# Recurrent mixer: one stage for inputs, turns and solved triangles, and both norms inside the scan

## The diff under test

Stages 1 to 5 above become one stage (`rwkv_inputs`, now with convolution, turns and solve), and stages 2 and 7 are taken apart: statistics and reciprocal roots in the new first stage, the rest inside the scan.

- The new stage has seven loads; `pairs` is replaced by `of_head` (128x8 per chunk) and `to_head` (8x512), so head sums stand in 8 partitions and the reciprocal is taken of 8x512 elements before a second matmul spreads it back to 128 partitions.
- Squares go from VectorE to ScalarE, the k factor too; one exponential of three is gone (alpha is made from the shifted running product), the scaling of the logarithm moves into the exponential's `scale`.
- TensorE turns the convolution's columns, value, alpha, beta and kappa, and makes the gate, in the PSUM tile `turn`; ScalarE copies all of them.
- The solve's products lie in PSUM in two rounds of 16 units. The 32x32 diagonal blocks are pulled out by ScalarE (blocks 2 and 3) and VectorE (blocks 0 and 1) into `spots`, with no mask; VectorE's 32x32 transposition spreads them to a triangle per partition, the 31 steps follow as before, a second transposition and four copies place them in `solved`. No DRAM is used.
- In the scan the spans move in consecutive iterations, and eight iterations are added behind the last unit. VectorE gets one to three further instructions in nearly every iteration: `norm_conv` in iterations 0 to 11, `set_norm` in 12 to 27, `norm` in the eight iterations behind each tile. ScalarE gets four Silu and four Sqrt. SyncE loads four gain tiles and the first piece of `w_out` behind the masks, the second piece behind the last unit.
- `project_rows` keeps its two weight buffers as two tensors instead of one; its instructions are the same.

```diff
@@ the new stage
             @block.tensor
+                turn_rows(0, conv)
                 pe.wait_ge(loaded, LOADS)
...
+                pe.wait_ge(squared, RC)
                 for c in range(RC):
+                    last = nc.tensor.matmul(sum_[:RW_HEADS], of_head[:, c], tmp[:, c], start=(c == 0), stop=(c == RC - 1))
+                last.then_inc(summed, 1)
...
+                pe.wait_ge(inverted, 1)
+                for c in range(RC):
+                    nc.tensor.matmul(acc[:, c], to_head[:, c], length[:], start=True, stop=True).then_inc(given, 1)
+                turn_rows(4, xm[:, V_AT:V_AT + RC])
...
+                pe.wait_ge(ready, 2)
+                for n in range(2):
+                    if n:
+                        pe.wait_ge(pulled, BLOCKS)
+                    for m in range(ROUND):
+                        t, c, h = RW_UNITS[n * ROUND + m]
...
+                        last = nc.tensor.matmul(pairs[:, m], o.alpha[f, c, tokens], o.beta[f, c, tokens], start=True, stop=True)
+                    last.then_inc(paired, 1)
+                turn_rows(12, o.alpha)
+                turn_rows(16, o.beta)
...
+        def pull(copy, n, blocks):
+            for part in parts(blocks):
+                copy(spots[part, :, n * ROUND:(n + 1) * ROUND].rearrange("p s u -> p u s"), pairs[part, :, part]).then_inc(pulled, 1)
+
+        def place(copy, blocks):
+            for part in parts(blocks):
+                copy(o.solved[part, :, part], spots[part].rearrange("p t u -> p u t")).then_inc(placed, 1)
...
             @block.vector
+                v.reciprocal(length[:], length[:]).then_inc(inverted, 1)
...
-                then(v.reciprocal(tmp, tmp))
...
+                then(v.transpose(by_row.rearrange("p t s -> p s t"), spots[:]))
...
+                v.transpose(spots[:], inverse.rearrange("p s t -> p t s")).then_inc(back, 1)
+                dve.wait_ge(back, 1)
+                dve.wait_ge(zeroed, 1)
+                place(v.tensor_copy, (0, 1))
@@ the scan
-    spans_at = {UNITS + 1 + k: SPANS - BLOCKS + k for k in range(BLOCKS)}
-    spans_at.update({(t + 1) * RW_HEADS + 1 + 2 * k: t * BLOCKS + k for t in range(TILES - 1) for k in range(BLOCKS)})
-    iterations = range(-2, UNITS + 1 + BLOCKS)
+    spans_at = {(t + 1) * RW_HEADS + 1 + k: t * BLOCKS + k for t in range(TILES) for k in range(BLOCKS)}
+    CONV_STEPS, SET_STEPS, NORM_STEPS = 3, 4, 8
+    norm_at = [(t + 1) * RW_HEADS + 1 + BLOCKS for t in range(TILES)]
+    iterations = range(-2, norm_at[-1] + NORM_STEPS)
...
+                for dst, src in ((conv_gain, "conv_gain"), (conv_shift, "conv_shift"), (gain, "rw_gain"), (shift, "rw_shift")):
+                    sp.dma_start(dst[:], a[src]).then_inc(gains_in, 16)
+                early.load(sp, (0,))
+                sp.wait_ge(state_done, UNITS)
+                early.load(sp, (1,))
...
+                    if 0 <= i < CONV_STEPS * TILES:
+                        norm_conv(i // CONV_STEPS, i % CONV_STEPS)
+                    elif 0 <= i - CONV_STEPS * TILES < SET_STEPS * TILES:
+                        set_norm((i - CONV_STEPS * TILES) // SET_STEPS, (i - CONV_STEPS * TILES) % SET_STEPS)
+                    for t in range(TILES):
+                        if 0 <= i - norm_at[t] < NORM_STEPS:
+                            norm(t, i - norm_at[t])
...
-    with Stage(nc, f"{name}_norm") as s:
```

More of the change, by code:

```diff
@@ L1744, in _ @@
                 mix(MIXED - 1)
-def conv_norm(nc, g, name, rows, g_dram, b_dram, y):
-    with Stage(nc, name) as s:
[L1750 to L1753, removed]
+RW_UNITS = [(t, c, h) for t in range(TILES) for h in range(2) for c in range(RC)]
@@ L1756, in _ @@
             def _(sp):
[L1757 to L1782, removed]
@@ L1785, in rwkv_inputs @@
[L1785 to L1811, removed]
-                    sp.dma_start(dst[:], a[src]).then_inc(loaded, 16)
[L1814 to L1836, removed]
@@ L1868, in _ @@
                 v = nc.vector
[L1869 to L1870 removed]
+                then = Chain(dve, s.sem("steps"))
                 dve.wait_ge(loaded, LOADS)
+                v.tensor_scalar(less[:], col[:, KA], -1.0, 1.0, ALU.mult, ALU.add).then_inc(less_done, 1)
                 for c in range(RC):
[L1873 to L1874 removed]
@@ L1893, in _ @@
-                dve.wait_ge(ready, RC)
-                then(v.tensor_tensor(o.kappa[:], k2[:], o.beta[:], ALU.mult))
-                then(v.tensor_tensor(o.beta[:], o.beta[:], tmp, ALU.mult))
-                then(v.tensor_tensor(o.rho[:], o.grown[:], xm[:, R_AT:R_AT + RC], ALU.mult))
-                then(v.tensor_copy(o.value[:], xm[:, V_AT:V_AT + RC]))
-def rwkv(nc, g, name, a, o, y, room, early_loads):
-    UNITS = TILES * RW_HEADS
-    units = [(t, c, h) for t in range(TILES) for h in range(2) for c in range(RC)]
+                    v.tensor_scalar(kk[:, c], key[:, c], col[:, KK, c:c + 1], None, ALU.mult).then_inc(times, 1)
@@ L1907, in rwkv @@
     flat = lambda buf: buf.rearrange("p a n -> p (a n)")
-    own = ExitStack()
-    rows = {x: room[:, j * TILES:(j + 1) * TILES] for j, x in enumerate(("alpha", "beta", "kappa", "value"))}
-    left = room[:, 4 * TILES:]
-    small = [left[:, 2 * j:2 * j + 2].rearrange("p a (s t) -> p (a s) t", t=SPAN) for j in range(2)]
-    cols_of = {"alpha": o.alpha, "beta": o.beta, "kappa": o.kappa, "value": o.value}
-    for x, buf in rows.items():
-        turn_cols(nc, g, f"{name}_turn_{x}", cols_of[x], RC, [buf[:, t] for t in range(TILES)])
```

418 lines of the change are left out of this document (241 added, 177 removed).

## What the kernel has to compute

```
u = conv31(u) + conv_b;  y_conv = silu(layer_norm(u, conv_ln_g, conv_ln_b))
decay = exp(-exp(w_log));  a = sigmoid(rw_a0 + ad @ rw_a2);  g = sigmoid(gd) @ rw_g2
kk = k * rw_kk / max(norm(k * rw_kk), 1e-12) per head;  k = k * (1 + (a - 1) * rw_ka)
S_t = S_{t-1} diag(w_t) - (S_{t-1} kk_t)(kk_t * a_t)^T + v_t k_t^T;  y_t = S_t r_t
y_rw = layer_norm(y_rw) per head * rw_lnx_g + rw_lnx_b
y_rw = (y_rw + sum(r * k * rw_rk) * v) * g
y1 = concat[y_conv, y_rw] @ w_out
```

## The kernel as it stood

| | |
|---|---|
| median of 3 runs | 3556.65 us |
| profiled execution, its own time | 3566.27 us |
| its span | 3564.5 us |
| PE, DVE, ACT, POOL busy over the whole span | 84%, 68%, 36%, 23% |
| from conv_turn's first instruction to the scan's first matmul | 1655.4 to 1813.1 us |
| scan | 1813.1 to 1996.0 us |
| norm stage, to hybrid_out's first matmul | 1996.0 to 2026.9 us |

### One profiled run, no edit

How to read it: one execution, slowest core, us unless ns; L and a number is a source line. 1 busy time by engine, 2 the same in 40 slices (tenths; PEclk the granted TensorE clock), 3 DMA queues, 4 the chain that set the end, 5 groups by cost and what they waited for, 6 DMA issues and landing times. The chain is left out here.

```text
span 3564.5 us, 45305 instructions
## 1 busy us (share of the span) xinstructions
PE 2990.1 (84%) x15491; PEld 2432.5 (68%) x15491; DVE 2441.1 (68%) x3977; ACT 1298.8 (36%) x2201; POOL 811.6 (23%) x603
## 2 busy tenths in 40 slices
PE   6889969995897799697369648788879999999995
PEld 2886756664776566455247447787868888888884
DVE  1667765646587656487644666788877777777778
ACT  1325425433563344223212213255443333333331
POOL 0001100220020003100012103467543333333331
PEclk9999979997998899798679879899989999999997
DMA  5781369965106799421000203334678888888884
GB/s 197 267 300 33 116 228 358 346 255 187 55 0 230 288 361 352 151 79 50 15 15 1 71 13 101 97 101 154 192 224 317 319 329 321 324 326 324 323 318 170
DMA packets 229669, 704.63 MB, mean 198 GB/s; under 512 B 29940, under 2 KB 108916, under 8 KB 210692
## 3 DMA queue, kind: packets, MB, share of 16 engines
q1 hardware_dynamic: 182568, 481.31, 37.6%
q0 software_dynamic: 46944, 221.27, 17.1%
HBM read 645.32 MB, written 57.18 MB: 197 GB/s over the span
## 5 line engine op out<-in xcount | busy, mean ns | idle before, releaser
L456 PE MATMUL peer_chunks_low<-peer_chunks_down_hi,peer_chunks_bent_hi 128*128 128x512 f32 x768 | 299.7, 390 | 2.5 <-DVE peer_chunks_bent_lo L2911 2.5
L458 PE MATMUL peer_chunks_low<-peer_chunks_down_hi,peer_chunks_bent_lo 128*128 128x512 f32 x768 | 300.8, 392 | 0.0
L457 PE MATMUL peer_chunks_low<-peer_chunks_down_lo,peer_chunks_bent_hi 128*128 128x512 f32 x768 | 300.7, 391 | 0.0
L2785 POOL DMA_INDIRECT peer_chunks_got_up<-in_peer_u_rows,peer_rows_at x128 | 197.3, 1541 | 273.8 <-DVE peer_chunks_got_up L2915 249.4
L456 PE MATMUL peer_chunks_risen<-peer_h_hi,peer_chunks_up_hi 128*128 128x384 f32 x640 | 216.0, 338 | 4.0 <-DVE peer_chunks_up_lo L2892 4.0
L458 PE MATMUL peer_chunks_risen<-peer_h_hi,peer_chunks_up_lo 128*128 128x384 f32 x640 | 215.8, 337 | 0.0
L457 PE MATMUL peer_chunks_risen<-peer_h_lo,peer_chunks_up_hi 128*128 128x384 f32 x640 | 215.4, 337 | 0.0
L2791 POOL DMA_INDIRECT peer_chunks_got_down<-in_peer_v,peer_rows_at x128 | 131.3, 1025 | 293.5 <-DVE mod L2927 287.1
L2896 DVE TENSOR_TENSOR peer_chunks_down_lo<-hT,peer_chunks_down_hi 128x1024 fp32r<-128x1024 f32 x128 | 156.3, 1221 | 19.0 <-ACT peer_chunks_down_hi L2850 11.3
L2927 DVE SCALAR_TENSOR_TENSOR mod<-peer_chunks_got_down,peer_chunks_shares,mod 128x1024 f32<-128x1024 f32 x128 | 163.9, 1280 | 4.3 <-DVE peer_chunks_shares L2920 1.2
L456 PEld LDWEIGHTS peer_chunks_low<-peer_chunks_down_hi,peer_chunks_bent_hi 128*128 128x128 f32 x768 | 144.6, 188 | 32.2 <-issue 3.7
(11 more groups left out here) (659 smaller groups left out, 8497.4 us busy)
## 6 DMA issues: line engine op xcount, KB each, us to landing
moe_raw<-in_moe_gate_up SPq DMA_DIRECT2D x32, 2048.0 KB, 9.0
hT<-in_peer_v SPq DMA_DIRECT2D x128, 512.0 KB
hT<-in_peer_u SPq DMA_DIRECT2D x112, 512.0 KB, 4.2
fox_o<-in_side_w SPq DMA_DIRECT2D x80, 512.0 KB, 5.7
peer_w<-peer_ahead_stage SPq DMA_DIRECT2D x24, 1024.0 KB, 7.2
peer_chunks_weights<-peer_w SPq DMA_DIRECT2D x128, 192.0 KB
mla_o<-in_side_w SPq DMA_DIRECT2D x40, 512.0 KB, 4.9
moe_raw_dn<-in_moe_down SPq DMA_DIRECT2D x16, 1024.0 KB, 9.1
```

Of the source, the lines that this page charges most:

```text
L456: nc.tensor.matmul(out, l_hi, r_hi, start=start, stop=False)
L457: nc.tensor.matmul(out, l_hi, r_lo, start=False, stop=False)
L458: return nc.tensor.matmul(out, l_lo, r_hi, start=False, stop=stop)
L2785: pool.indirect_dma_start(got_up[:, c % GOT], None, a["peer_u_rows"], bass.IndirectOffsetOnAxis(ap=rows_at[:, c:c + 1], axis=0)).then_inc( ...
```

## Expected

Bound by relays where one or two engines work and others wait, and by TensorE in the scan. Saved 63 (first stage) + 24 (tail) - 1 (scan) = 86 us, from 3556.65 to 3471; own range 3464 to 3482, with A and B 3461 to 3491.

## On the chip

The kernel now needs 2.4% less time.

The changed kernel takes 3471.8 us (median of 4 runs, 3468.16 to 3476.24), the kernel before 3557.55 us on the same chip: ratio 0.9757, interval 0.974 to 0.9774. That is 85.8 us less; forecast were 86 and 3471. In a second set of runs of both kernels the ratio was 0.9762 (0.9734 to 0.979).

The account below looks back on a forecast made before the run.

Parts of the forecast that it names:

- three signs of being wrong: Scan over 190 us, first stage over 110 us, or hybrid_out waiting for w_out.
- Loads, statistics, scans: First stage's opening: loads 5.9 us, VectorE's scaling, statistics and scans 11.1; TensorE and ScalarE, not VectorE, end last.
- Head sums and spreading: First stage, TensorE: four head-sum matmuls 6.8 us, four spreading matmuls again 6.8, both cold.
- Pair products: First stage, TensorE: two rounds of 16 products, the first 2.79 us at the higher clock, round two 2.9.
- Block moves: First stage's solve: pulls 0.7 us, transpositions 1.2, placements 1.1 each; at double price 7.5 us off the saving.
- Rival A: First stage: block moves and a cold TensorE eat part; saved 46 us instead of 63, time 3488; chance 0.14.
- 31 steps: First stage's solve, VectorE: same shapes as before, so again 33.5 us.
- Scan: Scan: VectorE's added work, some 40 us, hides behind TensorE; 0 us, +1 as value, bound +17.
- Rival B: Scan: the insertions on VectorE delay TensorE, +16 us, time 3487; chance 0.09.
- C: Scan: TensorE's clock stays at 0.50 throughout, 84 to 148 us more, time 3587; chance 0.04.
- Tail: Behind the scan's last add: 30.9 us gone, 7 in its place; saved 24, bounds 22 and 25.
- the first term: First stage, up to the scan's first matmul: saved 63 us, bounds 54 all cold and 68 all warm.

Follow-up runs that it names:

- the first profile: The changed kernel as first profiled, unedited: scan 175.9 us against 182.9 in the kernel before, low clock level for 3.5 us of it; median time 3471.8 us.

## Afterwards

### Why the prediction was right

The mechanism held: a relay with fewer hands in the first stage, insertions that TensorE's work hides in the scan, and a tail cut down to one tile's norm. None of the three signs of being wrong came up. One term was mis-sized, and one source of difference stands in no term.

- **Loads, statistics, scans:** this part held. VectorE was released 5.15 us after the start (forecast 5.9). That TensorE and ScalarE end last in this part held too (VectorE waits 1.8 for the root).
- **Head sums and spreading:** I had 6.8 for each, all at clock 0.50. The sums took 4.67, their later part at the higher clock, and the spreading 7.16 at 0.50. Root and reciprocal came 3.7 earlier.
- **Pair products:** the first round took 2.79 as forecast and began as soon as alpha stood (I had let it wait 2.2 more, for kappa and the gate); the second took 4.39, most of it at clock 0.50, 1.5 more than written.
- **Block moves:** this is the term that was mis-sized, with 7.4 forecast and 11.8 measured. The step of 128 bytes is the cause, as the dense instructions beside show. Rival A's mechanism was there, at 4.4 of its 7.5 us. Its other half, a TensorE at the low level throughout, came only in part: 1.5 lost in the second round, against 3.7 and 2.2 that came earlier.
- **31 steps:** 33.5 us forecast and measured (1716.46 to 1749.98).
- **Scan:** +1 was forecast; it was 0.4 to 0.5, by pairs of profiles with equally long stretches at the low level. The 7.0 us less of the first profile isn't the change's. GpSimd and VectorE do meet as the earlier trace rows warned: the gain product L2213 took 0.67 to 1.04, GpSimd's products on average 664 ns for 614 without the insertions; all of it stayed in the slack. That agrees with the rule of the Trainium skill, "GPSIMD Engine Reference", section "1. Specifications", that the two contend when VectorE has two SBUF inputs, as L2213 has. Rival B is refuted, and C didn't occur.
- **Tail:** 7 forecast, 7.1 measured; 30.9 before. The second piece of `w_out` landed 4.9 us after its issue, 11 us ahead of hybrid_out's first matmul.

Put together without the scan's 7 us of clock, the terms give 62.0 + 23.8 - 0.5 = 85.3, against 85.8 by the medians. That it fits so well is luck, for three reasons. Inside the first term 3.7 and 2.2 gained and 4.4 and 1.5 lost cancel. That term isn't free of the clock either: in five profiles with the same first stage it took 94.2 to 97.3, so 62.0 could as well be 60.4 or 63.5. And the likely error of a median of four runs here, with 8 us of scatter, is 4 to 5 us. The forecast had no term for where in the scan the clock rises, which is worth up to 11.8 us in one execution, more than either side of its own range, 3464 to 3482. What is borne out is the size of each term to a few us, not the 86 to the last one.

### What to carry to other kernels

Work on an engine with slack was nearly free inside a loop that another engine filled, until the unit was full on its own engine too; from there three products of 0.7 cost 0.9 per unit. Count its busy time per iteration, not its share of the stage. Merge short stages first; the instructions that replace the DMA round trips were here 3 to 4 of 62 us. Before crediting a change with a few us in an untouched stretch, compare the granted clock there, and profile the same kernel twice.

### What the hardware showed unexpectedly

- Within one kernel the clock rose 3.5 or 29.3 us into the same scan, 11.8 us of time, with 34 and 35 us of idleness ahead.
- A 32x32-wise transposition of 128x1024 fp32 takes 1.25 us dense and 1.9 to 2.0 with one side stepping 128 bytes; ScalarE's 32x1024 copy 1.04 and 1.92, VectorE's 0.68 and 1.04.
- Two stretches that ran faster by 7 us at a higher clock brought no gain clear of the scatter, and a stage 600 us later took 11 longer in that profile. That the two are tied is not shown.
